# The 29th expert's first gate and up load, its second half issued as sixteen loads of 8 partitions

## The chip, the cores and the metric

One core of a Trainium2 chip runs the whole program. The metric is the device time of one execution in microseconds (us), as the median of several runs. Two programs of this kind can be told apart when their medians differ by some 0.2% (about 2.4 us).

## What is computed

A block of 256 tokens with 1024 features, all in fp32: two token mixers (a gated linear recurrence and a causal attention with a forget gate), merged, added to the input, and then a mixture of 32 experts, of which each token uses 4. The last part is what matters here; it reads every expert's weights once, 12 MB for each expert:

```
t = rmsnorm(x, g_ffn)                                  # 256 x 1024
combine = top-4 softmax weights of t @ w_router + b    # 256 x 32
for e in range(32):
    gu   = t @ w_gate_up[e] + b_gate_up[e]             # 1024 x 2048 weights
    gate = min(gu[:, :1024], 7);  up = clip(gu[:, 1024:], -7, 7)
    glu  = gate * sigmoid(1.702 * gate)
    y    = ((up + 1) * glu) @ w_down[e] + b_down[e]    # 1024 x 1024 weights
    out += combine[:, e:e+1] * y
return rmsnorm(x + out, g_final)
```

## The kernel before

**The weights as chunks.** An expert's weights are cut into twelve chunks of 1 MB, each 128 partitions of 2048 fp32 elements (8 KB a partition): eight of gate and up (`w_gate_up`) and four of down (`w_down`). In the order of use they are numbered through, h = 0 to 383 (`ORDER`, `PLACE`). SBUF has 24 places of one chunk. `plan()` (lines 60 to 72) groups the chunks into loads, each (first chunk, number of chunks, place): single chunks and pairs for the first experts, quads of 4 MB from the ninth expert on (`QUAD_FROM`), pairs of 2 MB from the 29th expert on (`QUAD_TO` = 336 is its first chunk), and single chunks for the down weights of the last two experts. The last two experts are interleaved: gate and up of the 31st, gate and up of the 32nd, down of the 31st, down of the 32nd. A pair load is 128 partitions of 4096 elements; its first 2048 columns are the first chunk, the other 2048 the second.

**Who issues them.** All these loads are issued by SyncE (SP), one after the other in the order of the list, by `load_expert` (lines 361 to 375). Ahead of each, SP waits on the semaphore `chunk_done` until TensorE has used up what stood in the place before. Each landing adds 16 to the semaphore of its place, `loaded[p]`. The very last chunk goes as two halves of 512 KB (line 444 on), and after it `g_final` (line 449).

**Who uses them.** TensorE (PE) takes the chunks in the same order. At the first chunk of a load, `chunk_of` (about line 1690) waits until `loaded[p]` has reached 16 times `COUNT[load]`, the number of DMAs into that place so far. An expert is: bias (`gate_up_bias`, line 1596), eight gate and up chunks (`gate_up`, line 1621, 8 matmuls for each chunk), transposes (line 1633), four down chunks (`down`, line 1660, 8 matmuls each), and scatter into the accumulators (line 1667); the gathers of the next expert's tokens (line 1589) lie between. Each pass works on 64 tokens an expert. After the last scatter come the final norm and the stores.

The counting that the change touches is this:

```
for _i, (_h, _n, _p) in enumerate(LOADS):
    AFTER.append(max((_last.get(_p + _m, -1) for _m in range(_n))))
    TOTAL[_p] += 1 if _i not in BY_HALVES else 2 * (_i in BY_HALVES[::2])
    COUNT.append(TOTAL[_p])
```

Of the kernel before, what the change touches and what calls it, by code (L numbers as in the profile page):

```python
# [14 lines left out]
P = 128  # L15
# [13 lines left out]
CHUNK = 2048  # L29
# [4 lines left out]
GU_CHUNKS, DN_CHUNKS = KT, KT // 2  # L34
# [20 lines left out]
FIRST = [p + i for p in PAIR_AT for i in range(2)]  # L55
COMB_AT = 16
QUAD_FROM, QUAD_TO = EXP_CHUNKS * 8, EXP_CHUNKS * (N_EXP - 4)


def plan():  # L60
# [16 lines left out]
AFTER, COUNT, LOAD_OF, PLACE_OF, TOTAL = [], [], {}, {}, [0] * N_PLACES  # L77
_last = {}
for _i, (_h, _n, _p) in enumerate(LOADS):
    AFTER.append(max((_last.get(_p + _m, -1) for _m in range(_n))))  # L80
    TOTAL[_p] += 1 if _i not in BY_HALVES else 2 * (_i in BY_HALVES[::2])
    COUNT.append(TOTAL[_p])
    for _m in range(_n):
        _last[_p + _m] = _h + _m
        LOAD_OF[_h + _m], PLACE_OF[_h + _m] = _i, _p + _m
# [7 lines left out]
def hybrid_block(nc, x, g_mix, w_in, conv_w, conv_b, w_rg, b_rg, w_ig, b_ig, lru_lambda, b_f,  # L93
# [3 lines left out]
    with ctx:  # L97
# [6 lines left out]
        def sem(name):  # L104
            return ctx.enter_context(nc.semaphore(name))

        def alias(name, shape, dt, at):
            return nc.alloc_sbuf_tensor_at(name, shape, dt, offset=at)
# [55 lines left out]
        rows = alias("rows", [NVEC, P], F32, bias_at + 4 * 3 * P)  # L164
# [100 lines left out]
        loaded = [sem(f"slot{i}_loaded") for i in range(N_PLACES)]  # L265
# [73 lines left out]
        def _(sp):  # L339
            for t in range(TT):  # L340
                sp.dma_start(x_sb[:, t, :], x[0, t * P:(t + 1) * P, :]).then_inc(x_loaded[t], 16)
            def load_src(e, c, n):
                if c < GU_CHUNKS:
                    rows, i0 = w_gate_up[bass.ds(e, 1), c // 4 * 4 * P:(c // 4 + 1) * 4 * P, :], c % 4
                else:
                    j, i0 = divmod(c - GU_CHUNKS, 2)
                    rows = w_down[bass.ds(e, 1), 4 * j * P:4 * (j + 1) * P, :]
                return rows.rearrange("e (p i) n -> p (e i n)", i=4)[:, i0 * CHUNK:(i0 + n) * CHUNK]
# [14 lines left out]
            def load_expert(load):  # L363
                h, n, p = LOADS[load]
                e, c = ORDER[h]
                if AFTER[load] < 0:
                    free_after[place_at[p]]()
                else:
                    sp.wait_ge(chunk_done, MIX_CHUNKS + AFTER[load] + 1)
                to = {1: slot, 2: pairs, 4: quads}[n][p]  # L370
                if n < 4 or c < GU_CHUNKS:
                    sp.dma_start(to[:, :], load_src(e, c, n)).then_inc(loaded[p], 16)
                else:
                    sp.dma_start(to[:, :].rearrange("p (m x) -> p m x", m=2),
                                 w_down[bass.ds(e, 1), :, :].rearrange("e (m p i) n -> p (e m) (i n)", m=2, p=P)).then_inc(loaded[p], 16)
# [6 lines left out]
            for c in range(MIX_CHUNKS):  # L382
# [7 lines left out]
                if c in EARLY:  # L390
                    load_expert(EARLY[c])
# [18 lines left out]
                if c == 7:  # L410
                    for w, first in ((w_rg, 0), (w_ig, 1)):
                        heads = w.rearrange("(j two) i o -> two i j o", two=2)
                        for h in range(2):
                            o0 = HD * ((first + h) % 2)
                            sp.dma_start(gate_w[HD * h:HD * h + HD, :, o0:o0 + HD], heads[h]).then_inc(gatew_loaded, 16)

            load_expert(len(EARLY))
            sp.wait_ge(logits_ready, HEADS)
            for q in range(4):
# [7 lines left out]
            for load in range(len(EARLY) + 1, BY_HALVES[0]):  # L427
                if place_at[LOADS[load][2]] == at["mix2"]:
                    sp.wait_ge(chunk_done, C_WO + 2)
                    load_halves(BY_HALVES[0], 0)  # L430
                load_expert(load)
# [11 lines left out]
            h, _, p = LOADS[-1]  # L443
# [1396 lines left out]
```

## Time and profile before

| what | value |
| --- | --- |
| median of 3 runs | 1183.06 us (1182.71 to 1183.96) |
| the profiled execution | 1183.28 us, of which the span (first to last instruction) is 1181.5 us |
| PE busy | 1153.7 us, 98% of the span |
| DVE, ACT, POOL busy | 336.2, 268.2, 23.9 us |
| mean granted TensorE clock | 0.991 of full speed |
| bytes moved | 452.52 MB, mean 383 GB/s over the span |
| DMA rate by fortieths of the span, from the 11th to the 39th | 415 to 435 GB/s |

The page of the profile shows two phases. In the first quarter (the mixers and the router) PE, DVE and ACT are all at work and the DMA runs at 200 to 340 GB/s. From about 300 us on the experts run: PE is busy nine tenths or more of each slice, and the DMA engines move 415 to 435 GB/s until the last slice. A table by windows shows for each stretch how long the engines were busy, the granted clock as a share of full speed (1.00 is 2.4 GHz), the busy share of the 16 DMA engines, and the rate. The waits of PE name, for each instruction that stood idle, the load that released it. The chain of waits that ended last gives PE 83% and the DMA 16%.

### The profile page before, as it was taken

How to read it: one execution, taken by the hardware profiler on the slowest of the kernel's cores; microseconds unless marked ns; L12 is line 12 of the kernel's file. 1: busy time of each engine (PE TensorE's matmuls, PEld its weight loads, DVE VectorE, ACT ScalarE, POOL GpSimd, SP SyncE). 2: the span in 40 equal slices, each digit the busy share in tenths (PEclk: the TensorE clock that was granted, in tenths of full speed). 3: DMA queues.
4: the chain of work that ended last, by engine and by line, in shares of the span. 5: the costliest groups of instructions: out<-in, count | busy, mean ns of one | idle time of the engine just before them, and what ended most of it. 6: DMA issues, size and time to landing. Idle time of an engine off the chain costs nothing.

```text
span 1181.5 us, 14390 instructions
## 1 busy us (share of the span) xinstructions
PE 1153.7 (98%) x6265; PEld 582.6 (49%) x6265; DVE 336.2 (28%) x658; ACT 268.2 (23%) x449; POOL 23.9 (2%) x37
## 2 busy tenths in 40 slices
PE   9999999999999999999999999999999999999986
PEld 9998999986333333333433333333333333333322
DVE  6678987653211010101121010101010101010102
ACT  7767766342100100000101011001010000000002
POOL 1001102000000000000000000000000000000000
PEclk9999999998999999999999999999999999999999
DMA  9769766889999999999999999999999999999995
GB/s 295 213 219 304 242 224 207 284 336 329 427 429 425 429 428 432 431 430 428 415 433 427 429 431 433 428 429 430 431 428 428 435 427 427 430 425 428 428 424 240
DMA packets 70468, 452.52 MB, mean 383 GB/s; under 512 B 7066, under 2 KB 42370, under 8 KB 48772
## 3 DMA queue, kind: packets, MB, share of 16 engines
q1 hardware_dynamic: 70128, 451.27, 93.8%
q8 instruction: 51, 0.84, 0.3%
q10 hardware_dynamic: 276, 0.30, 0.1%
q14 instruction: 13, 0.11, 0.0%
HBM read 450.49 MB, written 1.07 MB: 382 GB/s over the span
## 4 chain that ended last, share of the span: by engine, by line
PE 83%; DMA 16%; another core or an unknown queue 1%; DVE 0%; ACT 0%; issue 0%; POOL 0%; POOLq 0%; DVEq 0%; ACTq 0%
PE pj L1621 31%; PE pj L1362 15%; PE gb L1660 14%; DMA quad<-in_w_gate_up 8%; DMA pair<-in_w_gate_up 4%; DMA slot<-in_w_down 3%; PE pj L1596 2%; PE s L1667 2%; PE pt L1667 2%; PE gb L1589 2%; PE ga L1589 2%; PE pj L1633 1%; PE pj L1345 1%; PE pj L1371 1%; PE pt L1371 1%; PE ga L1660 1%
## 5 line engine op out<-in xcount | busy, mean ns | idle before, releaser
L1621 PE MATMUL pj<-quad,GL 128*64 128x512 f32 x1280 | 286.2, 603 | 10.0 <-DMA quad<-in_w_gate_up 9.8
L1193 DVE TENSOR_SCALAR x_sb<-pj 128x512 f32<-128x512 f32 x32 | 22.1, 691 | 707.9 <-PE pj L1621 707.9
L1621 PEld LDWEIGHTS pj<-quad,GL 128*64 128x64 f32 x1280 | 90.5, 139 | 203.2 <-issue 182.9
L1660 PE MATMUL gb<-quad,x_sb 128*64 128x512 f32 x640 | 141.7, 595 | 0.0
L742 ACT ACTIVATE pj<-x_sb 128x512 f32<-128x512 f32 x31 | 18.6, 601 | 489.5 <-DVE x_sb L1193 489.5
L1621 PE MATMUL pj<-pair,GL 128*64 128x512 f32 x576 | 126.2, 594 | 3.3 <-DMA pair<-in_w_gate_up 3.3
L1362 PE MATMUL pj<-hT_hi,w_hi 128*128 128x256 f32 x424 | 120.8, 285 | 0.0
L1362 PE MATMUL pj<-hT_hi,w_lo 128*128 128x256 f32 x424 | 119.8, 283 | 0.0
L1362 PE MATMUL pj<-hT_lo,w_hi 128*128 128x256 f32 x424 | 117.9, 278 | 0.0
L879 DVE TENSOR_TENSOR w_lo<-mix,w_hi 128x1024 fp32r<-128x1024 f32 x79 | 95.3, 1247 | 37.5 <-ACT w_hi L568 36.6
L1660 PEld LDWEIGHTS gb<-quad,x_sb 128*64 128x64 f32 x640 | 44.2, 137 | 94.5 <-issue 80.1
L568 ACT ACTIVATE w_hi<-mix 128x2048 fp32r<-128x2048 f32 x38 | 72.7, 1913 | 52.1 <-PE pj L1362 45.2
L1621 PEld LDWEIGHTS pj<-pair,GL 128*64 128x64 f32 x576 | 40.2, 137 | 88.2 <-issue 80.8
L1362 PEld LDWEIGHTS pj<-hT_hi,w_hi 128*128 128x128 f32 x424 | 79.7, 188 | 3.4 <-issue 3.4
L1362 PEld LDWEIGHTS pj<-hT_lo,w_hi 128*128 128x128 f32 x424 | 80.4, 190 | 0.0
L1362 PEld LDWEIGHTS pj<-hT_hi,w_lo 128*128 128x128 f32 x424 | 79.5, 187 | 0.0
L754 ACT ACTIVATE x_sb<-gb 128x512 f32<-128x512 f32 x30 | 17.9, 597 | 209.8 <-PE gb L1660 209.8
L1660 PE MATMUL gb<-pair,x_sb 128*64 128x512 f32 x256 | 56.7, 595 | 0.0
L1621 PE MATMUL pj<-slot,GL 128*64 128x512 f32 x192 | 42.7, 596 | 0.2 <-ACT GL L758 0.2
L1660 PEld LDWEIGHTS gb<-pair,x_sb 128*64 128x64 f32 x256 | 17.7, 137 | 38.0 <-issue 32.7
L1596 PE MATMUL pj<-bgu,onehot 64*128 64x512 f32 x128 | 36.0, 639 | 0.2 <-PE pt L1647 0.2
L1667 PE MATMUL s<-x_sb,GL 64*128 64x512 f32 x124 | 35.0, 641 | 0.0
(371 smaller groups left out, 1072.9 us busy)
## 6 DMA issues: line engine op xcount, KB each, us to landing
quad<-in_w_gate_up SPq DMA_DIRECT2D x40, 4096.0 KB, 47.7
quad<-in_w_down SPq DMA_DIRECT2D x20, 4096.0 KB, 47.1
pair<-in_w_gate_up SPq DMA_DIRECT2D x36, 2048.0 KB, 22.3
pair<-in_w_down SPq DMA_DIRECT2D x14, 2048.0 KB, 18.8
mix<-in_w_in SPq DMA_DIRECT2D x27, 1024.0 KB, 5.7
slot<-in_w_gate_up SPq DMA_DIRECT2D x24, 1024.0 KB, 7.6
slot<-in_w_down SPq DMA_DIRECT2D x15, 1024.0 KB, 10.8
mix<-in_w_lru_out SPq DMA_DIRECT2D x4, 1024.0 KB, 5.5
```

The costliest lines, as they stand in the source:

```text
L568: act.activation(w_hi[c % 2][:, :, :], mix[c % MIX_RING].rearrange("p (k n) -> p k n", k=KT), ACT.Identity).then_inc(hi_ready, 1)
L742: act.activation(to[:, :], gate, ACT.Sigmoid, scale=ALPHA).then_inc(sig_ready, 1)
L754: act.activation(Y, gb[:, :], ACT.Identity).then_inc(y_ready, 1)
L879: v.tensor_tensor(w_lo[c % MIX_RING][:, half, :], src[:, half, :], w_hi[c % 2][:, half, :].bitcast(F32), ALU.subtract).then_inc(ready, 1)
L1193: v.tensor_scalar(gate, pj[0][:, :], LIMIT, None, ALU.min).then_inc(gate_ready, 1)
L1362: last = mm(to, w[:, k, a * P:(a + 1) * P], x_[:, k, :], start=(k == 0 and n == 0), stop=(k == KT - 1 and n == 2))
L1371: last = mm(out_banks[pair][t][:, :], x_[:, k, t * P:(t + 1) * P], w[:, 2 * m:2 * m + 2, :].rearrange("p a n -> p (a n)"), start=(k == 0 a ...
L1589: last = mm((ga, gb)[b][:, k % 4 * P:(k % 4 + 1) * P], x2[:, t, k * P:(k + 1) * P], sel[:, t, :, :], start=(t == 0), stop=(t == TT - 1))
L1596: mm(pj[b][:, :], onehot[half, 2 * i:2 * i + 2, :].rearrange("p h s -> p (h s)"), bgu[half, :], start=start, stop=False, skip_group_check= ...
L1621: last = mm(pj[q // 2][h:h + SLOTS, :], hg[:, c, i, :], w[:, q * 512:(q + 1) * 512], start=(pair == 0 and c == 0), stop=(c == GU_CHUNKS - ...
L1660: last = mm(to[h:h + SLOTS, :], actT[:, f % 4, f // 4, :], w[:, a * D + q * 512:a * D + (q + 1) * 512], start=(f == 0), stop=(f == KT - 1))
L1667: last = mm(acc[t][q][:, :], selWT[h:h + SLOTS, i, t * P:(t + 1) * P], Y[h:h + SLOTS, :], start=first, stop=True, skip_group_check=True)
```

## The change

The load that begins at chunk 336, the 29th expert's first pair, is 128 partitions of 4096 elements, 2 MB. It is now 17 DMAs. The first moves the front 2048 columns of all 128 partitions (1 MB). Sixteen more move the rear 2048 columns, each 8 partitions of 2048 elements (64 KB): partitions 0 to 7, 8 to 15, and so on to 120 to 127. All 17 add 16 to the same semaphore, and the count that PE waits for at the first chunk of this load and of all later loads into the same place is raised by 16 DMAs. The same bytes go to the same addresses; no other load and no instruction of another engine is changed.

```
+PARTED, PARTS = QUAD_TO, 16
...
     TOTAL[_p] += 1 if _i not in BY_HALVES else 2 * (_i in BY_HALVES[::2])
+    TOTAL[_p] += PARTS * (_h == PARTED)
...
-                if n < 4 or c < GU_CHUNKS:
+                if h == PARTED:
+                    rear = slice((n - 1) * CHUNK, n * CHUNK)
+                    sp.dma_start(to[:, :rear.start], load_src(e, c, n)[:, :rear.start]).then_inc(loaded[p], 16)
+                    for part in range(PARTS):
+                        rows = slice(part * P // PARTS, (part + 1) * P // PARTS)
+                        sp.dma_start(to[rows, rear], load_src(e, c, n)[rows, rear]).then_inc(loaded[p], 16)
+                elif n < 4 or c < GU_CHUNKS:
                     sp.dma_start(to[:, :], load_src(e, c, n)).then_inc(loaded[p], 16)
```

On SP, at the end of the 28th expert's loads, this stands in a row before (a `quad` is a buffer of four chunks, a `pair` of two; behind it the source and the shape):

```order
L372 DMA quad20_122<-in_w_gate_up 128x8192 [waits chunk_done]
L372 DMA quad12_123<-in_w_gate_up 128x8192 [waits chunk_done]
L374 DMA quad16_124<-in_w_down 128x2x4096 [waits chunk_done]
L372 DMA pair0_107<-in_w_gate_up 128x4096 [waits chunk_done]
L372 DMA pair2_108<-in_w_gate_up 128x4096 [waits chunk_done]
L372 DMA pair4_109<-in_w_gate_up 128x4096 [waits chunk_done]
L372 DMA pair6_110<-in_w_gate_up 128x4096 [waits chunk_done]
```

And now, at the same place on SP:

```order
L380 DMA quad20_122<-in_w_gate_up 128x8192 [waits chunk_done]
L380 DMA quad12_123<-in_w_gate_up 128x8192 [waits chunk_done]
L382 DMA quad16_124<-in_w_down 128x2x4096 [waits chunk_done]
L375 DMA pair0_107<-in_w_gate_up 128x2048 [waits chunk_done]
L378 DMA pair0_107<-in_w_gate_up 8x2048 x16
L380 DMA pair2_108<-in_w_gate_up 128x4096 [waits chunk_done]
L380 DMA pair4_109<-in_w_gate_up 128x4096 [waits chunk_done]
L380 DMA pair6_110<-in_w_gate_up 128x4096 [waits chunk_done]
```

Nothing changes its place: one issue has become seventeen, of which only the first waits for anything, and what followed it follows the sixteenth small one. The instructions of PE, which waits for these loads, stand in the same order as before.

## Rows read from the trace of the kernel before

**Rows 1.** The page: the span, and the busy time of the compute engines.

```profile
span 1181.5 us, 14390 instructions
...
PE 1153.7 (98%) x6265; PEld 582.6 (49%) x6265; DVE 336.2 (28%) x658; ACT 268.2 (23%) x449; POOL 23.9 (2%) x37
```

**Rows 2.** Busy time by windows, with granted clock, DMA share and rate.

```profile
core 0: us, PE busy (x) PEld busy (x) DVE busy (x) ACT busy (x) POOL busy (x), PEclk, DMA share, GB/s
1010.00:1018.00 8.00, 5.78 (x22) 1.90 (x22) 0.00 (x0) 0.00 (x0) 0.00 (x0) 0.79 1.01 432
1060.00:1110.00 50.00, 48.87 (x238) 18.72 (x238) 6.96 (x13) 5.25 (x11) 0.00 (x0) 1.00 1.01 427
1160.00:1170.00 10.00, 9.36 (x42) 2.53 (x38) 0.00 (x0) 2.08 (x3) 0.00 (x0) 1.00 0.65 265
```

**Rows 3.** The timeline of PE: start, duration, what ran, idle time before it.

```profile
start us, us, engine line op out<-in xcount [idle before <-releaser]
1012.24 8.35 PE L1621 MATMUL pj<-quad,GL 128*64 128x512 f32 x29 [2.22 <-DMA quad<-in_w_gate_up]
...
1061.36 13.95 PE L1621 MATMUL pj<-pair,GL 128*64 128x512 f32 x64
...
1100.18 3.65 PE L1621 MATMUL pj<-pair,GL 128*64 128x512 f32 x16 [1.13 <-DMA pair<-in_w_gate_up]
...
1124.64 3.65 PE L1621 MATMUL pj<-pair,GL 128*64 128x512 f32 x16 [0.88 <-DMA pair<-in_w_gate_up]
1129.54 3.65 PE L1621 MATMUL pj<-pair,GL 128*64 128x512 f32 x16 [1.25 <-DMA pair<-in_w_gate_up]
...
1159.07 1.94 PE L1660 MATMUL gb<-slot,x_sb 128*64 128x512 f32 x8 [0.25 <-DMA slot<-in_w_down]
1161.65 1.94 PE L1660 MATMUL ga<-slot,x_sb 128*64 128x512 f32 x8 [0.64 <-DMA slot<-in_w_down]
```

**Rows 4.** DMA from 1158 to 1170 us: busy tenths, GB/s, slices of 0.3 us.

```profile
DMA  9999999999999999866655554554455455554210
GB/s 437 437 437 410 423 437 437 396 382 382 396 437 382 410 437 396 328 287 287 273 246 246 246 218 191 218 205 205 191 218 218 205 205 218 218 218 164 96 41 0
```

**Rows 5.** DMA packets and instruction fetches (q8: packets, MB, share), 300 to 1160 us.

```profile
DMA packets 20176, 368.41 MB, mean 428 GB/s; under 512 B 1991, under 2 KB 2119, under 8 KB 2146
...
q8 instruction: 32, 0.52, 0.2%
```

**Rows 6.** DMA packets, 0.8:1.9 us (with ACT's q10), 560:570 us.

```profile
DMA packets 21, 0.02 MB, mean 22 GB/s; under 512 B 8, under 2 KB 16, under 8 KB 21
...
q10 hardware_dynamic: 16, 0.00, 1.5%
...
DMA packets 191, 4.19 MB, mean 419 GB/s; under 512 B 16, under 2 KB 16, under 8 KB 16
```

**Rows 7.** Queue q8, 17.0 to 17.1 us, and packets, 17.1 to 17.4 us.

```profile
q8 instruction: 1, 0.02, 69.5%
...
DMA packets 331, 0.07 MB, mean 233 GB/s; under 512 B 271, under 2 KB 331, under 8 KB 331
```

**Rows 8.** The timeline of SP's issues: start, duration, line, load, count.

```profile
1006.63 0.33 SPq L372 DMA_DIRECT2D pair<-in_w_gate_up  x1
...
1066.48 39.10 SPq L372 DMA_DIRECT2D pair<-in_w_gate_up  x8
```

**Rows 9.** DMA issues: count, KB each, us to landing (pair: issued 1006.63).

```profile
bgu<-in_b_gate_up SPq DMA_DIRECT2D x4, 64.0 KB, 4.4
bdn<-in_b_down SPq DMA_DIRECT2D x4, 32.0 KB, 30.4
...
pair<-in_w_gate_up SPq DMA_DIRECT2D x1, 2048.0 KB, 49.5
```

**Rows 10.** DMA packets, 246 to 250 us (bgu), 570 to 585 us (bdn).

```profile
DMA packets 358, 1.49 MB, mean 373 GB/s; under 512 B 80, under 2 KB 80, under 8 KB 208
...
DMA packets 475, 6.21 MB, mean 414 GB/s; under 512 B 80, under 2 KB 208, under 8 KB 208
```

## The prediction

> **What bounds the kernel now.** The page comes first: PE is busy 1153.7 of 1181.5 us [rows 1], which alone would say that PE is the bound. The windows say more. From 1060 to 1110 us the DMA engines are busy all the time too (share 1.01, 427 GB/s) beside a PE that is busy 48.87 of 50 us, and the granted clock is full (1.00, which is 2.4 GHz); only from 1160 us on does the DMA share fall to 0.65 [rows 2]. So two streams of nearly the same length run side by side, the weights and the matmuls, and what counts is how often PE catches up with the weights. The timeline of PE shows it from the loads of this change on: the changed load's own eight chunks start at 1061.36 with no wait, then PE waits for loads 1.13 us (until 1100.18), 0.88 (1124.64), 1.25 (1129.54), 0.25 (1159.07) and 0.64 (1161.65), 4.15 us in all [rows 3]. At each of these five points PE starts at the moment of a landing. Whatever moves all landings after 1060 us moves the end, as far as these waits reach.
>
> The last thing to see is how the stream ends. In slices of 0.3 us its rate is about 380 to 437 GB/s until 1162.8, then falls, stands at 191 to 218 from 1164.9 to 1168.8, and is 0 at 1169.7 [rows 4]. Half the rate for 4 us is eight engines of sixteen still at work, while the other eight have run out. A load is landed only when its last engine is done, so the late eight set each landing and the early eight are 1169.7 - 1164.9 = 4.8 us ahead of them (plus or minus a slice, 0.3). Where the lead comes from: from 300 to 1160 us there are 32 instruction fetches, 0.2% of the time of sixteen engines [rows 5], 860 x 16 x 0.002 = 27.5 us; on eight engines that is 3.4 us each, and between 2.6 and 4.3 with the rounding of the share. So a lead of 4 to 5 us has built up along the whole stream if the fetches use one half only, an estimate that fits the plateau.
>
> **The change part by part.** Which engines a narrow load uses. The first load of ACT, 8 rows of 512 B, leaves 16 packets, of which 8 are rows; so 8 are completions, and there are 8 engines in it. A wide load has 16 completions: 16 packets under 512 B beside the 8 KB rows from 560 to 570 us [rows 6]. The sixteen new loads of 8 partitions thus run on eight engines each. I take it that these are the same eight each time.
>
> Bytes. At 428 GB/s [rows 5] the rear half, 1.049 MB, takes all sixteen engines 2.45 us. On eight engines it takes 4.90. The eight that carry it get +2.45 us, the other eight -2.45. The sixteen completions are sixteen more packets on each of the eight; the 16 packets of 0.8 to 1.9 us took 1.5% of 16 x 1.1 us [rows 6], 0.0165 us each, so +0.26. Together **+2.71 us on one eight, -2.45 us on the other**.
>
> If the early eight carry it, they end at 1164.9 + 2.71 = 1167.6 and the late eight at 1169.7 - 2.45 = 1167.25, and the last landing is 2.1 us earlier (1.8 to 2.4 with the slice, and never more than 2.45). Do PE's waits pass that on? At 1100.18 PE came 1.13 us early, so it gains 1.13 there. At 1124.64 it now comes at 1122.63 and the load at 1122.54, so the wait of 0.88 is gone and 2.0 are gained. At 1129.54 the load lands at 1127.44 and PE would be there at 1126.28, so a wait of 1.2 us stays and PE starts 2.1 us earlier than before. At 1159.07 and 1161.65 both sides are 2.1 earlier [rows 3]. Nothing of the gain is lost: what is late next is the same late eight, level with the early eight now. **-2.1 us**.
>
> SP's side. One issue of a pair load takes 0.33 us of SP [rows 8], so sixteen more take 5.3. What covers it: the load is issued at 1006.63 and lands 49.5 us later [rows 9], and SP spends 39.10 us on eight issues from 1066.48 on [rows 8], which is waiting for room, not work. SP's next issues come later by 5.3 us at most, out of a lead of 50. Without that cover the loads behind would be late by those 5.3 us. Cost taken: nothing. PE's wait counts 17 landings in place of one, and nothing new is queued behind it: PE reaches this load at 1061.36, while it lands at 1006.63 + 49.5 = 1056.1 [rows 3, 9].
>
> What a narrow piece costs more than its bytes is not in the trace in this shape. The nearest rows are two sets of loads of 32 partitions. Four of 64 KB (bgu) lie in 246 to 250 us: 1.49 MB moved [rows 10] where 4 us at 428 would be 1.71, so 0.52 us were lost, beside the 0.61 us of their own 0.262 MB: they cost f = 1.85 times their bytes. Four of 32 KB (bdn) lie in 570 to 585 us: 6.21 MB for 6.42, 0.49 us lost beside 0.31, so f = 2.6. With such a factor on the 4.90 us of the early eight, the last landing moves by 4.9 f - 2.45 + 0.26 - 4.8 = 4.9 f - 7.0 us: -2.1 for f = 1, +2.1 for 1.85, +5.7 for 2.6. I take f = 1 for the forecast: the new pieces are rows of 8 KB like those of the stream around them, which run at full rate, while bgu's are of 2 KB and bdn's of 1 KB; and sixteen of them walk over all 128 partitions, where the biases' loads share 32. Both other ends stay for the range.
>
> The sum: the profiled execution took 1183.28 us, 0.22 over the median of 1183.06; -2.1 gives 1181.2 for it and **1181.0 for the median** (own range 1180.4 to 1181.8).
>
> **The rivals.** *The late eight carry the narrow loads.* No row names an engine. Then the late half ends 2.71 us later, every landing with it, and the five waits grow: 1183.06 + 2.71 = 1185.8, slower. It decides at the first byte, since nothing else limits the landings. The sign against it is thin. The first fetch, at 17.0 us, takes 69.5% of sixteen engines for 0.1 us, that is 1.11 us of one engine; in the 0.3 us behind it, 331 - 271 = 60 packets of 1 KB are moved [rows 7], which at 26.75 GB/s an engine (0.038 us each) is 0.3 / 0.038 = 7.8 for each of eight engines. So eight engines were still in the load of 1 KB rows, none of them held up by the fetch, and the fetch sat with the eight ahead. What had held eight back by then were ACT's narrow loads on eight engines. Fetches and narrow loads thus seem to lie on different halves, 4 to 1.
>
> *Narrow pieces contend.* Several engines write into few partitions at once, as the biases' loads did. Price 4.9 f - 7.0; it is slower than before from f = 1.43 on, and by over 0.2% from f = 1.91. At bgu's f: 1185.1; at bdn's: 1188.8. For it: both rows. Against it: the eight engines are spread over several of the sixteen loads at a time, since nothing keeps them in step. Where landings come over 2 us late, PE's wait grows past 2.2 us, and after a wait of 2.22 at 1012.24 [rows 3] the granted clock of that stretch was 0.79 [rows 2] and 29 matmuls took 8.35 us, where 32 take half of 13.95; the 2.0 us lost there would be mostly taken back by the later waits.
>
> *The limit belongs to the partitions, not to the engines.* If bgu's loads ran at about half rate (0.262 MB in 0.61 + 0.52 us, 232 GB/s) because 32 partitions take no more, then moving bytes from late to early engines does not relieve the late half: the rear half's rows still go into the same 128 partitions at the same limit as the stream beside them. Nothing is gained: 1183.1. The Trainium skill has such a rule (SBUF — State Buffer, "Door 1: The DMA port swizzle (why `[64,N]` ≈ `[32,N]`)"): a transfer's rate follows from how many of 16 ports its partitions reach, some 27 GB/s each; 32 partitions reach eight, which bgu's 232 GB/s agrees with, and 8 neighbouring ones reach two. By that figure, an estimate, sixteen narrow loads strictly in turn would take 1.049 MB / 54 GB/s = 19.4 us, and the sum would be +12.4 us; I hold strict turn for unlikely, for the reason given above.
>
> *It does not shift.* Loads of 8 KB rows could use other engines each time: then no half gains, 1183.1 too.
>
> **How the numbers follow.** The forecast 0.48. Contention 0.31: f between about 1.2 and 1.9, 0.17 (-1.1 to +2.3), f over 1.9, 0.14. The late eight 0.10. No gain, by partitions or by changing engines, 0.11. About 0.2% (2.37 us: below 1180.7 or above 1185.4) can be told from no change. Faster: the forecast lies 0.3 us short of that bound, a quarter of its chance, 0.12. Slower: 0.14 + 0.09 of the late eight, and a little, 0.24. Same: 0.64. The range begins at 1180.4, the forecast's own lower end, and goes up to 1186.0, which takes in the late eight and f up to 2.0; above lie about 0.11, below about 0.05.
>
> **What the profile after would show.** Among the DMA issues one load of 1024 KB and sixteen of 64 KB. Right: no half-rate plateau in the last slices, the rate falling from full to 0 within 2 to 3 us at about 1165 to 1168, and the waits at 1100 and 1124 smaller or gone. Wrong by the late eight: a plateau of about 10 us in place of 4, with landings 2.7 later. Wrong by contention: a dip of the rate at about 1045 to 1060 us, packets longer there, and PE's first wait grown. Wrong by no gain: the plateau is gone or shorter, and the last byte still lands at about 1169.7.

## The result and the profile after

The changed kernel takes 1190.75 us (median of 4 runs, 1189.46 to 1191.16) where the kernel before takes 1182.88 (4 runs): 7.9 us more, a ratio of 1.0069 with a 95% interval of 1.0057 to 1.0081. The forecast was 1181.0, its range 1180.4 to 1186.0. The profiled execution of the changed kernel took 1191.16 us, its span 1189.3 against 1181.5 [rows 1].

The change is there as written. These are DMA issues of the changed kernel (load, count, KB each), and then SP's issues on the timeline (start, duration, line, load, count):

```profile
pair<-in_w_gate_up SPq DMA_DIRECT2D x1, 1024.0 KB
pair<-in_w_gate_up SPq DMA_DIRECT2D x16, 64.0 KB
```

```profile
1004.99 0.33 SPq L375 DMA_DIRECT2D pair<-in_w_gate_up  x1
1005.36 19.75 SPq L378 DMA_DIRECT2D pair<-in_w_gate_up  x16
1025.16 16.95 SPq L380 DMA_DIRECT2D pair<-in_w_gate_up  x3
```

SP needed 19.75 us for the sixteen issues, not 5.3. What held it is not shown; waiting for room, as the prediction read SP's long issues in [rows 8], is the likely reason. It cost nothing: after the last of them the stream stays full for another 20 us. What happens when the pieces are moved is in the windows of the changed kernel (columns as in [rows 2]):

```profile
1030.00:1045.00 15.00, 14.88 (x70) 4.72 (x68) 0.00 (x0) 0.60 (x1) 0.00 (x0) 1.00 0.98 415
1045.00:1064.00 19.00, 15.15 (x76) 6.41 (x71) 5.48 (x14) 2.85 (x7) 0.00 (x0) 1.00 1.01 269
1064.00:1164.00 100.00, 90.90 (x424) 31.91 (x424) 12.59 (x22) 7.64 (x15) 0.00 (x0) 1.00 1.01 426
```

For 19 us the rate is 269 GB/s, while the DMA engines count as busy all the time (share 1.01). Before, the same 19 us moved 426 GB/s:

```profile
1045.00:1064.00 19.00, 19.00 (x96) 7.40 (x94) 5.48 (x14) 2.85 (x7) 0.00 (x0) 1.00 1.00 426
```

The loss is (426 - 269) / 426 x 19 = 7.0 us of the whole stream. Only 1 MB of what moves in it is the changed half; the rate that falls is that of the whole stream. Behind the stretch nothing more is lost (426), and ahead of it only what its beginning reaches into the first window (415). PE shows it at once (timeline of the changed kernel):

```profile
1053.29 7.09 PE L1668 MATMUL gb<-quad,x_sb 128*64 128x512 f32 x32 [1.28 <-DMA quad<-in_w_down]
...
1064.24 3.65 PE L1629 MATMUL pj<-pair,GL 128*64 128x512 f32 x16 [2.81 <-DMA pair<-in_w_gate_up]
1068.90 3.65 PE L1629 MATMUL pj<-pair,GL 128*64 128x512 f32 x16 [1.00 <-DMA pair<-in_w_gate_up]
...
1169.54 1.94 PE L1668 MATMUL ga<-slot,x_sb 128*64 128x512 f32 x8 [0.63 <-DMA slot<-in_w_down]
```

The eight gate and up chunks of the 29th expert, of which the changed load brings the first two, were one run of 64 matmuls without a wait, from 1061.36 [rows 3]. Now PE waits 2.81 us for the changed load and 1.00 to 1.24 us for each of the three pair loads after it. Its last wait for a load ends at 1169.54, where it ended at 1161.65: +7.9, as much as the whole difference. The wait of 2.81 us did not lower the granted clock (1.00 in both windows).

The end of the stream has changed its form too. From 1166 to 1178 us, in slices of 0.3 us:

```profile
GB/s 437 382 355 369 328 355 369 355 382 369 355 369 355 382 341 341 300 259 246 232 178 137 123 55 55 41 55 55 55 41 41 55 55 55 55 41 27 27 0 0
```

Before, eight engines stood alone at the end for 4 us at 191 to 218 GB/s [rows 4]. That plateau is gone, as it should be if bytes moved between engines. In its place stands one of 41 to 55 GB/s, from 1172.9 to 1176.8: by the rate two engines (2 x 26.75 = 53.5) which end 4 to 5 us after the rest.

### The profile page after: what moved, and what is told of

Its sections match the earlier page's. It is cut to its first block, busy times and chain, and to the rows that moved or that the text cites. A ratio compares the mean times of both kernels' runs of the same rounds, so it can differ in the third digit from the quotient of the medians.

```text
span 1189.3 us, 14406 instructions
## 1 busy us (share of the span) xinstructions
PE 1151.4 (97%) x6265; PEld 579.8 (49%) x6265; DVE 336.3 (28%) x658; ACT 268.1 (23%) x449; POOL 23.3 (2%) x37
## 2 busy tenths in 40 slices
DMA packets 70724, 452.52 MB, mean 380 GB/s; under 512 B 7194, under 2 KB 42498, under 8 KB 48900
## 4 chain that ended last, share of the span: by engine, by line
PE 74%; DMA 24%; another core or an unknown queue 1%; DVE 0%; ACT 0%; issue 0%; SPq 0%; DVEq 0%; ACTq 0%
PE pj L1629 27%; PE pj L1370 15%; DMA quad<-in_w_gate_up 12%; PE gb L1668 12%; DMA pair<-in_w_gate_up 8%; DMA slot<-in_w_down 3%; PE s L1675 2%; PE pj L1604 2%; PE pt L1675 2%; PE ga L1597 2%; PE gb L1597 2%; PE pj L1641 1%; PE pj L1353 1%; PE pj L1379 1%; PE pt L1379 1%; PE ga L1668 1%
```

## The experiments

Four causes of the 7.9 us were considered. **P**: the pieces go into neighbouring partitions of SBUF, which share a way in. **H**: the pieces read neighbouring rows of the source. **D**: each small DMA costs a fixed time. **S**: bytes moved to engines that end last. All losses below are read from the stream's rate and compared with the 427 GB/s that the kernel before moves from 1040 to 1070 us.

| run | us | before, same chip | ratio (95% interval) |
| --- | --- | --- | --- |
| e1 one rear load of 128 | 1181.98 | 1182.14 | 1.0001 (0.9992 to 1.0011) |
| e2 16 strided | 1189.94 | 1182.14 | 1.0061 (1.0048 to 1.0075) |
| e3 strided in SBUF alone | 1188.39 | 1182.14 | 1.0054 (1.0039 to 1.0070) |
| e4 strided in the source alone | 1189.76 | 1182.14 | 1.0062 (1.0047 to 1.0078) |
| e5 2 of 64 | 1188.92 | 1182.50 | 1.0052 (1.0036 to 1.0069) |
| e6 4 of 32 | 1189.04 | 1182.50 | 1.0053 (1.0036 to 1.0070) |
| e7 8 of 16 | 1188.74 | 1182.50 | 1.0050 (1.0033 to 1.0067) |
| e8 partitions 0 to 63 alone, strided | 1180.86 | 1182.50 | 0.9993 (0.9983 to 1.0002) |
| e9 partitions 64 to 127 alone, strided | 1188.71 | 1182.44 | 1.0052 (1.0032 to 1.0071) |
| e10 17 partitions, one engine | 1181.88 | 1182.44 | 0.9995 (0.9985 to 1.0004) |
| e11 34 partitions, two engines | 1184.00 | 1181.77 | 1.0019 (1.0009 to 1.0029) |
| e12 51 partitions, three engines | 1186.04 | 1181.77 | 1.0036 (1.0022 to 1.0050) |

**e1, the cut alone.** `PARTS` is 1, so the loop issues one rear load of 128 partitions.

```
-PARTED, PARTS = QUAD_TO, 16
+PARTED, PARTS = QUAD_TO, 1
```

> The rear half goes as one load of 128 partitions x 2048 instead of sixteen of 8; the front half as in the changed kernel. All theories: about the kernel before, 1182 to 1184 us; the split into a front and a rear load costs at most one completion (0.02 us). If it is slower by several us, the loss of 7.9 us comes from the cutting into front and rear and not from the narrow pieces.

Measured: no difference, 0.2 us below before and well inside the interval. The loss belongs to the pieces.

**e2, the same pieces on other partitions.**

```
-                        rows = slice(part * P // PARTS, (part + 1) * P // PARTS)
-                        sp.dma_start(to[rows, rear], load_src(e, c, n)[rows, rear]).then_inc(loaded[p], 16)
+                        far = slice(part // 4 * 32 + part % 4, part // 4 * 32 + 32, 4)
+                        sp.dma_start(to[far, rear], load_src(e, c, n)[far, rear]).then_inc(loaded[p], 16)
```

> Sixteen loads of 8 partitions as in the change, but each takes every fourth partition of a block of 32 (0, 4, ..., 28; 1, 5, ..., 29; ...) in place of 8 neighbours, both in the source and in SBUF. Same bytes, same count of DMAs and completions, same eight engines. Theory P (neighbouring partitions share a way into SBUF): the stream no longer drops, 1181 to 1184.5 us. Theory H (eight neighbouring rows of the source, 32 KB apart, are read slowly): also 1181 to 1184.5, since rows are now 128 KB apart. Theory D (each small DMA costs a fixed time on its engines): as the changed kernel, 1189.5 to 1191.5.

By its time alone this looks like D: +7.8 us. The rate of e2 from 1038 to 1068 us, in slices of 0.75 us, says otherwise:

```profile
GB/s 459 350 393 393 481 415 371 393 492 382 426 393 459 459 393 350 153 229 197 208 218 262 229 229 229 306 415 426 382 295 240 175 218 186 240 306 415 437 459 393
```

There are two dips to about half the rate, with a recovery to 415 between them, where the changed kernel has one long dip, in the same slices:

```profile
GB/s 415 415 437 415 437 415 415 382 459 339 284 273 240 240 229 251 208 251 219 273 164 262 251 328 273 328 208 273 339 273 295 262 306 350 393 437 393 415 459 437
```

A fixed cost for each DMA would not be expected to switch on and off among sixteen equal ones.

**e3 and e4, one side each.** In e3 SBUF gets the strided partitions and the source rows are neighbours; e4 is the reverse.

```
+                        near = slice(part * P // PARTS, (part + 1) * P // PARTS)
+                        sp.dma_start(to[far, rear], load_src(e, c, n)[near, rear]).then_inc(loaded[p], 16)    # e3
...
+                        sp.dma_start(to[near, rear], load_src(e, c, n)[far, rear]).then_inc(loaded[p], 16)    # e4
```

> As e2 in SBUF (every fourth partition), but the source rows are 8 neighbours as in the change; so the rear half's rows land permuted and one chunk of one expert is computed from the wrong rows. P: as e2, 1181 to 1184.5 us. H: as the changed kernel, 1189.5 to 1191.5. D: 1189.5 to 1191.5.

> The other way round: 8 neighbouring partitions in SBUF as in the change, source rows every fourth; again one chunk is computed from permuted rows. P: as the changed kernel, 1189.5 to 1191.5 us. H: as e2, 1181 to 1184.5. D: 1189.5 to 1191.5.

Measured: +6.2 and +7.6 us. P's number failed for e3 and held for e4, H's failed for both, and D's held for e4 and was 1.1 us too high for e3. The form of the dip follows SBUF, not the source. The rate of e3, and then of e4, in the same slices:

```profile
GB/s 350 502 393 437 415 328 502 415 426 404 470 382 404 229 208 186 208 240 240 208 284 273 415 382 393 382 208 218 197 218 197 218 393 371 502 437 371 415 502 437
```

```profile
GB/s 393 437 393 415 437 371 437 415 459 371 437 393 393 295 317 229 262 240 186 251 197 219 251 208 240 284 360 339 328 328 262 295 273 350 229 273 317 240 350 393
```

e3, with the source as in the change, has e2's two separate dips; e4, with SBUF as in the change, has its one long dip. So H is out, and what matters is which partitions the pieces enter. The sixteen strided pieces come in order: the first eight fill partitions 0 to 63, the other eight 64 to 127. That suggested P2: an engine's usual partitions are a way into SBUF that is already full, and a piece that another engine brings there shares it. No row names an engine or its partitions; which partitions are an engine's own is part of the theory.

Where the dip begins can be told in bytes. These are the packets from 0 us to the beginning of the dip, of the changed kernel (to 1045.3 us) and of e2 (to 1050 us):

```profile
DMA packets 65599, 400.51 MB, mean 383 GB/s; under 512 B 6523, under 2 KB 41827, under 8 KB 47333
```

```profile
DMA packets 65744, 401.64 MB, mean 383 GB/s; under 512 B 6570, under 2 KB 41874, under 8 KB 47380
```

With neighbours the dip begins at 400.5 MB (e4, to 1047.6 us: 400.45), with strided pieces 1.1 MB later (e3, to 1047.9 us: 401.57). Eight pieces are 0.52 MB on eight engines, and 1.05 MB of the whole stream go by meanwhile. So the first eight pieces cost rate as neighbours and none when strided, although both fill partitions 0 to 63: it does not go by the half of SBUF alone. The 47 completions (packets under 512 B) between the two points are close to the 48 of six engines with eight pieces each, which speaks for six of the eight engines being ahead and two behind.

**e5, e6, e7, without a shift.** The rear half as 2, 4 or 8 loads of neighbours; 64, 32 and 16 all divide by sixteen, so all engines take part and no bytes move between them. The count of completions agrees: the pages have 7098, 7130 and 7194 packets under 512 B against 7066 before, sixteen more for each load. The edit is `PARTS` = 2, 4, 8.

> The rear half as 2 loads of 64 neighbouring partitions on all sixteen engines (no bytes move between engines, only one more DMA than in e1). e2 and e3 ran at the full rate while eight engines wrote into every fourth of partitions 0 to 63 and dropped to 205 to 240 GB/s while they wrote into 64 to 127. Theory P2: an engine's usual partitions are a way into SBUF that is already full; a piece that another engine writes there shares it, and while that lasts all engines are slowed. A load of partitions 0 to 63 puts two engines on each of eight such ways: half rate, so 4.9 us in place of 2.45: +2.4 us or somewhat more, 1184 to 1186.5 us. Theory D (a fixed cost for each DMA, some 0.45 us as 7.9 us for sixteen): +0.9, 1183. Theory S (the shift to eight engines is what costs): no change, 1182.

> The rear half as 4 loads of 32 neighbouring partitions on all sixteen engines. P2: 32 partitions have the same eight ways as 64, so the same loss as e5, +2.4 us or somewhat more. D: twice e5's loss, +1.8. S: no change.

> The rear half as 8 loads of 16 neighbouring partitions, one row for each of sixteen engines. P2: 16 neighbours have four ways, a quarter of the rate if the engines keep in step: 9.8 us in place of 2.45, at most +7.3, and at least +2.5 where they drift apart; 1185 to 1190 us. D: +3.6, 1185.8. S: no change.

Measured: +6.4, +6.5, +6.2 us, the same within their intervals. S is out as the main cause, since nothing shifted. D is out, since 2 DMAs cost as much as 8. The packets of 1038 to 1068 us of e5, e6 and e7, in this order:

```profile
DMA packets 827, 9.95 MB, mean 332 GB/s; under 512 B 94, under 2 KB 94, under 8 KB 94
```

```profile
DMA packets 819, 9.29 MB, mean 310 GB/s; under 512 B 124, under 2 KB 124, under 8 KB 124
```

```profile
DMA packets 934, 10.16 MB, mean 339 GB/s; under 512 B 190, under 2 KB 190, under 8 KB 190
```

Of 427 GB/s over 30 us that is a loss of 6.7, 8.2 and 6.2 us. P2's size was wrong: it gave +2.4 us or somewhat more for e5 and e6, and the step from 4 ways (e7, 1185 to 1190 us, which held) to 8 (e5, e6) changed nothing. The Trainium skill (SBUF — State Buffer, "Door 1: The DMA port swizzle (why `[64,N]` ≈ `[32,N]`)") says that 64 partitions reach no more ports than 32; e5 and e6 cost the same, as this would have it (+6.4, +6.5). That 16 should be slower than 32 does not show in e7, so the equal cost is no proof that the count of ports sets it.

**e8 and e9, one half of the partitions each.** Both at the 31st expert's first load, with eight strided pieces of 64 KB, on the same eight engines.

```
+PARTED, PARTS = QUAD_TO + N_PLACES, 8
...
+                        far = slice((part // 4 + 0) * 32 + part % 4, (part // 4 + 0) * 32 + 32, 4)    # e8; e9: + 2 for + 0
```

> At the 31st expert's first load in place of the 29th's: front half whole, of the rear half only partitions 0 to 63, in 8 loads of every fourth partition of a block of 32; the rear rows of partitions 64 to 127 are not loaded (one chunk keeps old weights there), 0.5 MB less. P2: each of the eight engines writes only into its own partitions: no drop of the rate anywhere. D: a drop of some 3.6 us' worth, about 1183 to 1185. The end also tells which engines these are: if all eight were among the early ones, the late ones have 64 KB less, every landing after it comes 2.4 us earlier, and the time is about 1180. The last slices of the changed kernel (41 to 55 GB/s for 4 us, two engines) speak for two of the eight being late ones: then these two still land as before, 1181.5 to 1183 us, and the stream ends with some 2.4 us at 53 GB/s.

> The counterpart of e8, at the same load: of the rear half only partitions 64 to 127, in 8 loads of every fourth partition of a block of 32; the rear rows of partitions 0 to 63 are not loaded (one chunk keeps old weights there). Same bytes, same eight engines, same count of DMAs as e8; only the partitions differ. P2: every piece goes into partitions that other engines are filling, so all sixteen engines run at half rate (205 to 230 GB/s) while the six early ones of the eight work through their pieces (8 x 0.62 = 5 us), and once more while the two late ones do: two dips, some 5 us lost, the relief of the late six (2.4 us) buys nothing for the two; 1185 to 1188.5 us. D and S: as e8, 1180.9, no dip.

Measured: 1180.86 and 1188.71 us. DMAs, bytes, engines and place are the same; 7.9 us lie between partitions 0 to 63 and 64 to 127. The rate from 1095 to 1125 us, of e8 and then of e9:

```profile
GB/s 393 371 459 459 437 393 415 481 415 393 360 448 503 382 404 448 415 448 404 415 426 492 426 415 415 502 350 415 415 393 502 415 415 393 502 437 415 393 437 437
```

```profile
GB/s 415 481 393 393 437 459 437 415 437 415 426 404 382 459 382 208 240 197 229 229 218 273 197 273 415 415 360 339 328 208 175 284 142 295 371 459 437 415 350 459
```

e8 has no dip at all and e9 has two dips to half, as expected (its time is just above the 1185 to 1188.5 us). So P2's core holds as far as the times and rates go: these strided pieces are free in partitions 0 to 63 and dear in 64 to 127. That the first are the partitions which their engines fill anyway is P2's reading. That e9's first dip belongs to the six engines ahead and its second to the two behind is expected by P2 but not shown. On the other question, which of the engines are late, e8's time does not decide: 1180.86 lies between the times expected for the two cases, about 1180 and 1181.5 to 1183, and its ratio cannot be told from 1. Its last slices, 1156 to 1174 us in slices of 0.45 us, say a little:

```profile
GB/s 455 382 446 401 410 437 355 401 346 382 382 319 273 264 255 209 246 209 209 200 118 82 82 73 46 18 0 0 0 0 0 55 0 0 0 0 0 0 123 350
```

After a plateau of eight engines (200 to 246) there is a shorter one of about three and fewer (118 to 46, some 2.3 us). Had all late engines been relieved by 2.45 us, the eight would end together. But e1, where no bytes moved, ends with 109, 82 and 18 in the same slices too, so this tail is weak evidence by itself. That two of the late engines belong to the eight that carry narrow loads rests on the changed kernel's last slices, on e4's like it (44 to 55 GB/s for 3.75 us) and on the completions of six engines in e2.

**e10, e11, e12, how many engines it takes.** At the same load as e8: in place of the pieces one load of 17, 34 or 51 partitions from 64 on, which run on one, two and three engines (the pages have 7067, 7068 and 7069 packets under 512 B against 7066 before: one, two and three completions). By P2 other engines fill these partitions; they are called foreign here.

```
+                    rows = slice(64, 81)    # e10; e11: 64 to 98, e12: 64 to 115
+                    sp.dma_start(to[rows, rear], load_src(e, c, n)[rows, rear]).then_inc(loaded[p], 16)
```

> At the same load: of the rear half only one load of 17 partitions, 64 to 80 (the others keep old weights); 17 has no divisor above 1 up to 16, so by the pattern of 8 rows on eight engines it should run on a single engine. P2 with all engines slowed by one collision: that engine works 17 x 0.62 = 10.5 us on partitions that five others fill, and in this time the whole stream runs at about 210 to 240 GB/s; 1184 to 1190 us by whether the engine was an early or a late one. P2 with only the colliding engines slowed: no rate under 380 GB/s; the lone engine ends 8 us later than without, 1182 to 1187.

> As e10 with a load of 34 partitions, 64 to 97, in place of 17: two engines of 17 rows each (the largest divisor up to 16 is 2). e10's rate fell only to 376 to 400 GB/s while its one engine worked, which is about one engine's worth (428 - 27 = 401) and a little; in e9's second dip the rate was 210 GB/s while only two engines were at their pieces. L (each engine that writes into others' partitions takes about its own rate from the stream, no more): 428 - 2 x 27 = 374 GB/s, 340 to 375, while both are at work. G (from two engines on, all sixteen are halved): 205 to 240 GB/s for some 5 to 10 us, in one dip or two by whether the two are early or late. L: 1181 to 1184 us; G: 1184 to 1188.

> The same with 51 partitions, 64 to 114: three engines of 17 rows each. L: 428 - 3 x 27 = 347 GB/s, 300 to 350, 1182 to 1185 us. G: 205 to 240 GB/s, as e11 or longer, 1185 to 1189.

The rate of e10, e11 and e12 from 1095 to 1125 us:

```profile
GB/s 350 437 502 459 350 437 459 481 371 350 404 470 470 382 426 415 492 350 284 382 393 426 426 371 350 360 448 393 437 371 415 459 459 415 371 459 481 415 371 415
```

```profile
GB/s 437 459 415 393 437 415 481 371 404 448 426 415 218 186 339 175 186 295 208 175 295 197 197 284 382 426 426 415 481 393 415 415 371 481 437 437 371 481 415 415
```

```profile
GB/s 459 415 415 415 459 437 415 415 437 426 426 393 426 415 328 218 262 218 208 186 229 229 153 218 251 197 197 251 229 350 426 437 415 459 371 437 459 393 437 437
```

One engine in foreign partitions costs little: in its ten us (some 1105 to 1115) nearly all slices stay between 350 and 450, so e10's first expectation, that one collision slows all, failed. Of the second, the lone engine ends some 2.4 us behind the rest (20 to 27 GB/s in the last slices), not 8, and the time is just under its 1182 to 1187. Two engines bring the whole stream to about half for nine us, three for some eleven; the depth is the same. That is G by the rate, and L is out; e11's time, 1184.00, lies where both ranges end. The three loads differ in their partitions too (64 to 80, 97 and 114), and no run has two engines in 64 to 80 alone; it is not shown that the count of engines, and not the partitions, makes the difference. These three runs move 0.91, 0.77 and 0.63 MB less than the kernel before, 2.1, 1.8 and 1.5 us of the stream. Read against that, the means of these 30 us (413, 365, 349 GB/s of 427, or 1.0, 4.4, 5.5 us lost) give -1.1, +2.6, +4.0 us; measured were -0.6, +2.2, +4.3.

**What stays open.** Why so few engines in foreign partitions take half the rate of the stream is not shown, nor which engines are held up: the records have only the sum, and half of it is sixteen engines at half speed or eight that stand still. The ends speak for a loss shared by all. In slices of 0.75 us e8's rate stands at 208 to 262 GB/s for 3 us near its end and then runs out, and e9's at 229 to 240 for 3 us, some 8 us later. Eight engines that alone bore the loss would have fallen back by twice as much against the others, and the end of e9 would have another form. For the changed kernel the parts do not add up closely: 7.0 us of lost rate and the 2.7 of more work for the two late engines are 9.7, and 7.9 were measured. That the run was 1.6 us ahead of the one before when the load was issued (1004.99 for 1006.63 in [rows 8]) would close it for the one profiled execution, not for the medians.

## Why the prediction was wrong

- **What bounds the kernel**: right. Landings set PE's starts from 1060 us on, and what the stream lost reached the end (7.0 lost, 7.9 measured). A slip without effect: the eight chunks at 1061.36 are the 29th expert's, and only two of them are the changed load's.
- **Eight engines for each narrow load, bytes +2.71 and -2.45**: the count held. The page has 128 more packets under 512 B than before (7194 for 7066), 16 loads of eight completions. The plateau of eight at the end went away, as moved bytes would have it, and a load of 17 rows left one completion.
- **The early eight carry it**: wrong in part. By the ends of the streams two of the eight were late ones, and those two now end the stream at 41 to 55 GB/s. The sign from the opening, 4 to 1, was for one half or the other; a mixed set was not considered, and with it the forecast's -2.1 was out of reach even without contention: those two would have ended 2.7 us later.
- **f = 1**: the step that failed, and the largest. The narrow pieces were taken as free because their rows are of 8 KB and walk over all partitions. Neither made them free. What counts is which partitions they enter, as e8 against e9 shows with bytes, engines and DMAs equal, and whether they enter them as neighbours or strided, as the beginning of the dip shows. Reckoned as for the biases' loads, the 7.0 us lost beside 2.45 us of their own bytes are f = 3.9, where the forecast had 1 and the range ended at 2.0.
- **The price 4.9 f - 7.0**: wrong in its form. It charged the factor to the eight engines that carry the pieces and let their lead of 4.8 us pay for it. In [rows 10] the rate that fell was that of the whole stream; if the late engines lose as well, no lead covers anything, and the changed kernel's end fits that. Read so, the same two rows give 0.52 us for 0.262 MB and 0.49 us for 0.131 MB, that is 2.1 to 3.9 us for 1.049 MB and no credit from the lead. The measured 7.0 is still above both. The rival that this price belongs to, contention, had 0.31, and its sign came: the dip expected at about 1045 to 1060 us stands at 1045 to 1064.
- **The rival of the partitions**: near in its mechanism, since the partitions do matter, and wrong in its price. It was priced as a gain that does not come, 1183.1, with no loss in it. The dip of 19 us is near the 19.4 us that the prediction estimated by the Trainium skill's figure for pieces in turn; that looks like chance, since e2's strided pieces, which are not crowded into two ports, cost as much (+7.8).
- **SP's side**: right, nothing was lost there, although the issues took 19.75 us and not 5.3.
- **The clock**: the 2.0 us feared for waits over 2.2 us did not come. After 2.81 us of waiting, 16 matmuls took 3.65 us as elsewhere, at a granted clock of 1.00.
- **The range**: it ended at 1186.0 because contention was bounded by f = 2.0 and the lead.

## What to carry to other kernels

When the stream of loads is full, ask of a narrow load not only which engines carry it but which partitions it enters. Shifting bytes to engines that are ahead won nothing here, and two engines in partitions from 64 on brought the whole stream to about half its rate. Cut such a load along the free dimension, as e1 does at no cost, and price one that does not span 128 partitions as time of the whole stream, not only of the engines that carry it.

## What was not expected of the hardware

- Loads of 64, 32 and 16 partitions in a full stream cost the same 6.2 to 6.5 us for 1 MB, although all sixteen engines share the work, and 16 partitions cost no more than 64.
- One engine with a load of partitions from 64 on left the stream mostly at 350 to 450 GB/s; two brought it to 175 to 340, about half on the mean; a third lowered it no further.
- Eight loads of 8 partitions, 64 KB each, cost nothing when they entered every fourth partition of 0 to 63: 1180.86 us, with 0.5 MB less to move, and no slice of the rate from 1095 to 1125 us under 350 GB/s. In the first eight pieces of the changed kernel, 8 neighbours each of the same partitions, the rate fell.
